# Sixteen multiply-adds of the conditioning sum moved to other steps of a projection phase (float32, one core)

**Profile.** The page is one execution under the profiler, slowest core; times in us unless marked ns, Lnnn a source line. Parts: engine busy times, 40 slices in busy tenths (PEclk is TensorE's granted clock), DMA queues, the critical chain, the costliest instruction groups (busy, mean ns, idle before and its releaser), DMA issues. The chain is left out here.

```text
span 1566.0 us, 18566 instructions
## 1 busy us (share of the span) xinstructions
PE 1475.1 (94%) x7581; PEld 1111.8 (71%) x7581; DVE 630.0 (40%) x1129; ACT 253.0 (16%) x543; POOL 227.6 (15%) x305
## 2 busy tenths in 40 slices
PE   6997998997886999999999999999999999999997
PEld 2866655664563788778888887777776887877774
DVE  3488475332122577854452011333316983000002
ACT  2211211000001211322353001000002253000001
POOL 4082010000000200543345104000001000000000
PEclk9999998999998999999999999999999999999999
DMA  9986356999999588847754455988644403444540
GB/s 345 340 293 217 118 204 244 404 417 417 415 417 385 157 300 287 280 128 179 183 137 138 143 161 210 366 298 298 226 143 129 144 19 108 135 152 144 159 134 27
DMA packets 172028, 352.33 MB, mean 225 GB/s; under 512 B 6921, under 2 KB 134080, under 8 KB 154544
## 3 DMA queue, kind: packets, MB, share of 16 engines
q1 hardware_dynamic: 162816, 310.73, 56.2%
q0 software_dynamic: 9136, 40.55, 8.5%
HBM read 350.09 MB, written 1.16 MB: 224 GB/s over the span
## 5 line engine op out<-in xcount | busy, mean ns | idle before, releaser
L2455 PE MATMUL PS<-HT,ring 128*128 128x256 f32 x1616 | 352.5, 379 | 0.0
L2455 PEld LDWEIGHTS PS<-HT,ring 128*128 128x128 f32 x1616 | 307.5, 190 | 48.8 <-issue 8.6
L1696 PE MATMUL PS<-HT,ring 128*128 128x256 f32 x1152 | 260.8, 385 | 0.1
L1696 PEld LDWEIGHTS PS<-HT,ring 128*128 128x128 f32 x1152 | 217.6, 192 | 37.5 <-issue 9.1
L2765 DVE TENSOR_TENSOR hid<-PS,silu 128x512 f32<-128x512 f32 x22 | 15.2, 692 | 358.6 <-PE PS L2455 358.6
L2471 PE MATMUL PS<-ring,hid 128*128 128x512 f32 x320 | 140.6, 593 | 0.0
L2471 PEld LDWEIGHTS PS<-ring,hid 128*128 128x128 f32 x320 | 60.9, 190 | 67.9 <-issue 66.9
L1871 PE MATMUL PS<-ring,y_T 128*128 128x256 f32 x384 | 83.3, 380 | 0.0
L1871 PEld LDWEIGHTS PS<-ring,y_T 128*128 128x128 f32 x384 | 73.0, 190 | 9.7
L2650 ACT ACTIVATE silu<-PS 128x512 f32<-128x512 f32 x22 | 13.1, 597 | 394.8 <-PE PS L2455 394.8
L1209 PE MATMUL PS<-ring_extra,slot_rows 128*32 128x256 f32 x640 | 54.2, 446 | 13.7 <-DMA ring_extra<-in_expert_w_up 8.8
(11 more groups left out here) (553 smaller groups left out, 1730.5 us busy)
## 6 DMA issues: line engine op xcount, KB each, us to landing
ring<-in_hy_w_in SPq DMA_DIRECT2D x40, 1024.0 KB, 7.6
ada_stage<-in_ada_w POOLq DMA_DIRECT2D x24, 1024.0 KB, 7.6
ring<-in_ffn_w_gate SPq DMA_DIRECT2D x22, 1024.0 KB, 5.6
ring<-in_ffn_w_up SPq DMA_DIRECT2D x22, 1024.0 KB, 5.6
ring<-in_ffn_w_down SPq DMA_DIRECT2D x22, 1024.0 KB, 4.9
ring_extra<-in_expert_w_up SPq DMA_DIRECT2D x20, 1024.0 KB, 23.1
ring_extra<-in_expert_w_down SPq DMA_DIRECT2D x20, 1024.0 KB, 25.8
ring_extra<-in_expert_w_gate SPq DMA_DIRECT2D x20, 1024.0 KB, 20.0
```

Of the source, the lines that this page charges most:

```text
L1696: mm = pe.matmul(dst, w[:, k, half * P:(half + 1) * P], HT[:, k, :], start=(k == 0), stop=(k == KT - 1))
L2455: mm = pe.matmul(dst, w[:, k, m * P:(m + 1) * P], HT[:, k, :], start=(k == 0), stop=(k == KT - 1))
```

**Starting point.**

- median of three runs: 1569.56 us (1567.64 to 1569.78)
- the profiled execution: 1567.64 us, span 1566.0 us
- TensorE (PE) busy: 1475.1 us, 94% of the span
- VectorE (DVE) busy: 630.0 us, 40%
- ScalarE (ACT) busy: 253.0 us, 16%
- GpSimd (POOL) busy: 227.6 us, 15%
- mean granted clock of TensorE: 0.977
- phase of the change: about 507 to 970 us; the adds lie between 542 and 663 us

**Reference program.**

```python
cs = jax.nn.silu(c)
mod = cs @ ada_w[i] + ada_b[i]                     # 1024 -> 6 x 1024
sh1, sc1, g1, sh2, sc2, g2 = [m[:, None, :] for m in jnp.split(mod, N_MOD, axis=-1)]
h = rms_norm(x, norm_mix_g[i]) * (1 + sc1) + sh1
mix = hybrid_mixer_2(h, ...)
x = x + g1 * mix
h = rms_norm(x, norm_ffn_g[i]) * (1 + sc2) + sh2
x = x + g2 * swiglu(h, ffn_w_gate[i], ffn_w_up[i], ffn_w_down[i])

# in hybrid_mixer_2
z, xbc, dt_raw, q, k, v = jnp.split(h @ w_in, HY_SPLITS, axis=-1)
xbc = jax.nn.silu(causal_depthwise_conv(xbc, conv_w, conv_b))
y = ssd_chunked(xs, dt, A, bm, cm)                 # decays exp(a_cs[l] - a_cs[s]), masked products
```

**Modification.** The table that tells at which step and quarter each add stands is replaced. Before, add `a` stood at (a + 2, 3). After, add 0 stands at (1, 1), adds 1 to 5 at every second step from 2 to 10, adds 6 to 9 at (12, 1), (12, 3), (13, 1) and (13, 3), adds 10 to 14 at quarter 2 of steps 14 to 18, and add 15 at (19, 0). SyncE takes the steps of its stage loads from the same table. In a quarter VectorE does the add ahead of the convolution and of the decay differences.

```diff
-        add_at = {(s, 3): s - 2 for s in range(2, 18)}
+        add_at = {(1, 1): 0, (2, 0): 1, (4, 0): 2, (6, 0): 3, (8, 0): 4, (10, 0): 5, (12, 1): 6, (12, 3): 7,
+                  (13, 1): 8, (13, 3): 9, (14, 2): 10, (15, 2): 11, (16, 2): 12, (17, 2): 13, (18, 2): 14, (19, 0): 15}
```

**Effect.** The edit cost 0.78% of the run time.

The changed kernel took 1584.68 us (median of four runs, 1579.49 to 1586.91) where the kernel before took 1569.41 (also four). These four are on the slow side: over all 21 executions of this measurement the median is 1581.93 us (1574.96 to 1586.91). The ratio on record, 1.0078 with a 95% interval of 1.0055 to 1.0101, goes with the whole set; the two medians of four alone would give 1.0097. A second measurement, described under the experiments, gave 1.0061 (1.0047 to 1.0075). The change makes the kernel slower in both, by some 10 to 15 us.

What follows compares the result with a forecast made beforehand. TensorE was taken as the bound, with nothing to gain; waits of about 2.3, 2 and 2 us (first and second state products, gate rows) made +6.3 us, so 1575.9 us, 8 in 10 between 1571.5 and 1580.5.

Steps and rivals of the forecast that it cites:

- nothing could be gained: From 620 to 640 us TensorE is busy throughout at full clock, so places freed on VectorE can't shorten the phase.
- The mechanism of the waits: Adds 6 to 9: two 7.3 us rounds through one stage buffer can't fit a step, so decays and TensorE's products come late.
- The first step that failed: Start of the packed adds' chain: add 6 ends with step 11, near 613.8 us; add 9 then ends near 636 us.
- the first wait: TensorE at the first state product, before at 637.65 us, waits about 2.3 us for decays 0 and 1 behind add 9.
- The second step that failed: TensorE's waits ahead of the first two state products and the gate rows cost together +6.3 us; no clock term was given.
- The second state product: Before at 642.10 us; waits about 2 us more, as decays 2 and 3 stand behind add 10, near 643 us.
- The gate rows: TensorE's gate rows, at 678.52 us before, need add 15 and come about 2 us later still.
- The rounds that lead there: Adds 11 to 15 take five rounds of 7.3 to 9.2 us against TensorE's 8.9 us a step.
- The rival that the prediction named: Loads alone land in about 4 us, lag gone before the products: about 1570 us; within 0.2% 0.17, faster 0.03.

Runs made afterwards that it cites:

- A second measurement: The changed kernel, nothing altered, run once more beside two other kernels on the same chip: 1578.27 us, 1.0061 of the kernel before.

**Why the direction was right and the size too small.**

**The main cause.** Four adds of the conditioning sum, numbers 6 to 9, stand within two steps (weight tiles) of 7.35 us, and they share one stage buffer: each load is issued only when the add before it has ended. A round of issue, landing and add took 7.3 to 8.4 us in one profile and 6.9 to 7.2 in another, so two of them do not fit into a step, and the fourth add ended at 641.9 us. VectorE's first decay differences, from which the state products of TensorE get their weights, stand behind it in VectorE's queue; they came at 642.6 us in place of 629.2, and the first state product waited 6.4 us for them (4.3 us in the other profile). With these adds spread to one a step the kernel took 1568.1 us, and with a second buffer and the packed places kept 1569.4 us, against 1569.4 us for the kernel before in both cases; the changed kernel took 1584.7 us (1581.9 over all executions) against 1569.4 and, in a second measurement, 1578.3 us against 1568.1.

**That nothing could be gained was right.** The prediction read that TensorE was busy without a gap at full clock in this phase, so VectorE's freed places were worth nothing. The kernel with the packed adds spread, which keeps the rest of the new places, came out at 0.9997 of the kernel before.

**The mechanism of the waits was right.** The prediction named the round through the single buffer, the decay differences standing behind add 9, and the late gate rows (the products that sum the result of all sixteen adds), and forecast a slower kernel. All three are in the trace. The rounds were put at 7.3 us and measured 7.4, 8.4 and 7.3 us. The Trainium skill (SBUF — State Buffer, "The DMA setup-cost knee") fits a transfer as 2 us plus its bytes at 436 GB/s, an estimate of 4.4 us for 1 MB; from issue to the start of the add the loads of adds 8 and 9 took 6.05 and 4.9 us here, so the trace lies above it.

**The first step that failed: when the chain begins.** The prediction let add 6 end with step 11 and gave no landing time for its load. It ended at 618.8 us, where 613.8 had been forecast; 1.7 of these 5.0 us are the later start of the phase in this profile, and 3.3 us are its own. Its load can be issued only once step 10 has ended, as SyncE's queue is in order, and there it follows a weight tile and took 7.6 us to be usable. The landing from which the forecast built its rounds, 4.9 us, was of a load that goes ahead of its weight tile; the difference is 2.7 of the 3.3 us. With this one load issued a step earlier the first wait fell from 4.3 to 0.96 us and the time from 1578.3 to 1574.8 us on the same chip. The first wait had been put at 2.3 us. It was 6.4 us in one profile, from the late add 6 and a second round of 8.4 us, and 4.3 us in another, where add 6 was as late (3.2 us) but the rounds took 6.9 to 7.2 us.

**The second step that failed: a wait was counted as its own length only.** The forecast of 6.3 us had no term for TensorE's clock. In the two profiles of the changed kernel TensorE sat idle for 6.4 and 4.2 us, and for 4.3 and 3.0 us; in the stretches of 5 to 8 us around and behind these waits the granted clock averaged 0.50 to 0.79, where the kernel before has 1.00, and the work there took 3.8 and 4.8 us more: the part of the phase that holds the waits, 106.3 us long before the change, grew by 14.8 and 12.1 us, of which 11.0 and 7.3 were waits. With the load of add 6 issued a step earlier the waits were 1.9 us and less, and the clock stayed at 1.00. The Trainium skill (TensorE: Matmul & The Clock Gate, "What's actually happening") describes this: the throttled state of 1.2 GHz is the default one, and activity releases the array to 2.4 GHz. The trace agrees, with 0.50 granted from 641 to 646 us in one profile, behind the wait, and 1.00 again from 654 to 685 us, TensorE having worked without a gap since 641 us. When the waits were filled with identity products the clock stayed at 1.00 and this part of the phase grew by 10.1 us in place of 12.1, but the time of the whole kernel did not fall (1.0060 against 1.0061 of the kernel before). The first filling took 5.8 us where the wait had been 4.3, which is a part of the reason; the rest is open. So the clock's share is shown in this part of the phase and not in the total.

**The smaller terms.** The second state product was to wait about 2 us and waited 0.4 us in one profile and not at all in the other: the long first wait had already given VectorE the time. When the first wait was short, it did wait 1.9 us. The gate rows were to wait about 2 us and waited 4.2 and 3.0 us. The rounds that lead there, adds 11 to 15, had been put at 7.3 to 9.2 us and took up to 10.3 and 9.9 us; the load of add 15, issued only when add 14 had ended, took 7.9 us from issue to its add in the first profile. Waits forecast at 6.3 us in sum came to 11.0 and 7.3 us.

**The rival that the prediction named** was that loads that run alone, sent ahead of the weight tile, would land in about 4 us and the lag would be gone before the products ask. The load of add 8 had its weight tile behind it, but it took 6.05 us in one profile and 4.8 us in the other, so the lag was not made up.

**What to carry to other kernels.**

Where one buffer feeds a chain of work, count the round from issue over landing to the end of its use, and never place two uses closer than that; a second buffer made the same packed places free. The queue ahead of a load belongs to its landing time: from issue to use the load of add 6, right behind a tile of its own size, took 7.5 and 7.6 us, and those of adds 8 and 9, ahead of such a tile, 4.6 to 6.1; later in the phase loads ahead of their tile took up to 7.9 us as well. When a wait of TensorE of some microseconds is forecast, add a term for the clock that it may lose.

**What the runs showed of the hardware that was not expected.**

- Around and behind waits of TensorE of 3.0 to 6.4 us, stretches of 5 to 8 us show a mean granted clock of 0.50 to 0.79. In the kernels whose waits were 0.2 to 1.9 us it stayed at 1.00. The 4.3 us wait cost more clock (4.8 us with the 3.0 us wait behind it) than the 6.4 us wait did (3.8 us with the 4.2 us wait behind it), so the cost did not grow with the length of the wait.
- The changed kernel differed more between executions than the kernel before (1575.0 to 1586.9 us over both measurements, against 1566.8 to 1573.9 us). Its waits end chains of loads: the load of add 8 took 6.05 us to its add in one profile and 4.8 us in another, and the first wait was 6.4 and 4.3 us.
